# One GpSimd subtraction of 128x1024 in place of four of 128x256

**Profiler page.** How to read it: one execution, slowest core, us unless ns; L and a number is a source line. 1 busy time by engine, 2 the same in 40 slices (tenths; PEclk the granted TensorE clock), 3 DMA queues, 4 the chain that set the end, 5 groups by cost and what they waited for, 6 DMA issues and landing times.

```text
span 2836.1 us, 40948 instructions
## 1 busy us (share of the span) xinstructions
PE 2756.6 (97%) x12556; PEld 2232.5 (79%) x12556; DVE 1045.5 (37%) x2021; ACT 1066.6 (38%) x1565; POOL 1284.5 (45%) x1780
## 2 busy tenths in 40 slices
PE   7899999999999999999999999999999998999999
PEld 5678888888766888888887668788888876888887
DVE  7552241221367233311137352652211376422111
ACT  5454433332356444332242222443322425433222
POOL 5415545555541445545554234235455541355455
PEclk9999999999999999999999999999999999999999
DMA  4202323222320222222325122122222220132223
GB/s 140 75 30 89 101 88 107 97 96 90 107 67 30 82 96 96 97 93 98 98 95 117 63 72 88 50 67 97 92 98 96 97 83 23 52 97 96 96 97 104
DMA packets 70583, 245.01 MB, mean 86 GB/s; under 512 B 7999, under 2 KB 9407, under 8 KB 70496
## 3 DMA queue, kind: packets, MB, share of 16 engines
q1 hardware_dynamic: 66176, 237.01, 25.6%
q10 hardware_dynamic: 4320, 6.89, 1.1%
HBM read 239.67 MB, written 4.19 MB: 86 GB/s over the span
## 4 chain that ended last, share of the span: by engine, by line
PE 87%; DVE 5%; DVEq 3%; issue 2%; ACT 1%; PEld 1%; DMA 0%; PEldq 0%; ACTq 0%; POOL 0%; SPq 0%; POOLq 0%
PE ps L695 26%; PE ps L697 26%; PE ps L696 26%; PE ps L803 3%; DVEq L1033 2%; PE ps L776 2%; PE ps L789 1%; PE ps L967 1%; PE ps L727 1%; PE ps L739 1%; PE ps L958 0%; DMA w_raw<-in_w 0%; PEldq L870 0%; PEld ps L695 0%; PEld ps L697 0%
## 5 line engine op out<-in xcount | busy, mean ns | idle before, releaser
L330 POOL TENSOR_TENSOR w_lo<-w_raw,w_hi 128x256 fp32r<-128x256 f32 x1776 | 1284.3, 754 | 1551.0 <-ACT w_hi L343 1546.0
L695 PE MATMUL ps<-a_hi,w_hi 128*128 128x512 f32 x1984 | 785.4, 396 | 13.1 <-POOL w_lo L330 12.9
L696 PE MATMUL ps<-a_lo,w_hi 128*128 128x512 f32 x1984 | 775.7, 391 | 0.0
L697 PE MATMUL ps<-a_hi,w_lo 128*128 128x512 f32 x1984 | 775.3, 391 | 0.0
L343 ACT ACTIVATE w_hi<-w_raw 128x1024 fp32r<-128x1024 f32 x444 | 466.9, 1052 | 509.2 <-PE ps L697 480.6
L695 PE MATMUL ps<-b_hi,w_hi 128*128 128x512 f32 x1376 | 546.1, 397 | 6.3 <-DVE x L1186 5.1
L697 PE MATMUL ps<-b_hi,w_lo 128*128 128x512 f32 x1376 | 537.5, 391 | 0.0
L696 PE MATMUL ps<-b_lo,w_hi 128*128 128x512 f32 x1376 | 537.1, 390 | 0.0
L695 PEld LDWEIGHTS ps<-a_hi,w_hi 128*128 128x128 f32 x1984 | 374.8, 189 | 95.4 <-DVE a_lo L1044 11.7
L696 PEld LDWEIGHTS ps<-a_lo,w_hi 128*128 128x128 f32 x1984 | 374.7, 189 | 80.7 <-issue 4.1
L697 PEld LDWEIGHTS ps<-a_hi,w_lo 128*128 128x128 f32 x1984 | 374.5, 189 | 79.0
(11 more groups left out here) (255 smaller groups left out, 2248.0 us busy)
## 6 DMA issues: line engine op xcount, KB each, us to landing
w_raw<-in_w SPq DMA_DIRECT2D x444, 512.0 KB, 3.3
x<-in_x SPq DMA_DIRECT2D x4, 512.0 KB, 7.3
bias_rows<-bias_row ACTq DMA_DIRECT2D x1, 2048.0 KB
out_t<-x SPq DMA_DIRECT2D x8, 256.0 KB, 4.1
bias<-bias_rows ACTq DMA_DIRECT2D x1, 1536.0 KB, 7.3
lp<-in_lp ACTq DMA_DIRECT2D x2, 407.5 KB, 3.4
kt_tab<-in_kt_tab ACTq DMA_DIRECT2D x2, 256.0 KB, 3.9
diff<-in_diff ACTq DMA_DIRECT2D x1, 448.0 KB
```

Source lines behind the costliest of these rows:

```text
L330: lo = nc.gpsimd.tensor_tensor(w_lo[:, j, at:at + 2 * P], w_raw[:, j, at:at + 2 * P], w_hi[:, j, at:at + 2 * P].bitcast(F32), ALU.subtract)
L695: nc.tensor.matmul(out, w_h, hi, start=first, stop=False)
L696: nc.tensor.matmul(out, w_h, lo, start=False, stop=False)
L697: return nc.tensor.matmul(out, w_l, hi, start=False, stop=last)
```

**Timings so far.**

| what | value |
|---|---|
| median of 3 runs (lowest to highest) | 2839.41 us (2837.84 to 2843.96) |
| profiled execution: its own time, its span | 2837.84 us, 2836.1 us |
| TensorE busy | 2756.6 us, 97% |
| VectorE busy | 1045.5 us, 37% |
| ScalarE busy | 1066.6 us, 38% |
| GpSimd busy | 1284.5 us, 45%, 1780 instructions |
| granted TensorE clock, mean | 0.993 of full speed |
| chain that ended last | PE 87%, DVE 5%, DVE's sequencer 3%, issue 2%, ACT 1% |

**Computes.**

```python
# first block, for each of 2 layers
h = rms_norm(x, g_mix[l])
proj = h @ w_in[l]
...  # pooling, latent attention and gated recurrence
x = x + merged @ w_out[l]
h = rms_norm(x, g_ffn[l])
x = x + jnp.square(jax.nn.relu(h @ w_ff1[l])) @ w_ff2[l]
# second block: retention with windowed attention, then axial attention
x = x + y
h = rms_norm_2(x, norm_mlp[layer])
x = x + jnp.square(jax.nn.relu(h @ w_mlp_up[layer])) @ w_mlp_down[layer]
```

**Patch.** For each weight unit GpSimd made w_lo with four subtractions of 256 columns each, and raised the semaphore after the last. Now it makes it with one subtraction of 1024 columns, which raises the same semaphore. The waits ahead of it stay.

```diff
                     pool.wait_ge(unit_done, q * RING + j - RING + 1 + START)
-                    for at in range(0, 8 * P, 2 * P):
-                        lo = nc.gpsimd.tensor_tensor(w_lo[:, j, at:at + 2 * P], w_raw[:, j, at:at + 2 * P],
-                                                     w_hi[:, j, at:at + 2 * P].bitcast(F32), ALU.subtract)
-                    lo.then_inc(lo_ready, 1)
+                    nc.gpsimd.tensor_tensor(w_lo[:, j, :], w_raw[:, j, :], w_hi[:, j, :].bitcast(F32),
+                                            ALU.subtract).then_inc(lo_ready, 1)
```

**Predicted.** TensorE was taken to bound the kernel, hardly waiting for GpSimd in the long stretches. From 2839.4 us, 1.5 gained by joining and 9 lost in seven VectorE drains gave 2847 us, 0.27% slower, between 2836 and 2860.

**Outcome.** Slower: a run takes 0.83% more time than it did.

The changed kernel takes 2865.16 us (median of 4 runs, 2863.56 to 2868.92) against 2840.36 us for the kernel before (median of 4, 2837.84 to 2843.96). The ratio is 1.0083, with a 95% interval of 1.0068 to 1.0097: 24.8 us, or 0.8%, slower. The forecast was 2847 us and its range ended at 2860.

The account below looks back on a forecast made before the run.

Parts of the forecast that it names:

- Joining saves GpSimd's starts: On each weight unit: three starts fewer at 0.2 us, 2.4 us a unit, mostly idle time; 1.5 us of the span gained.
- VectorE waits for a whole subtraction: In the norms, VectorE waits for GpSimd's current subtraction: up to 2.4 us where it waited up to 0.75.
- The rival in which GpSimd lets VectorE in midway: A longer GpSimd instruction blocks VectorE no longer than a short one: 2838 us; chances 0.42 same, 0.08 faster.
- Such a norm loses some 1.5 us more: Norm at 412 us: four products took 1.86 us, not 1.16; with longer waits such a norm loses some 1.5 us more.
- Only seven drains of VectorE are concerned: In the chain of waits: seven VectorE drains of 1.6 to 2.1 us, at 1.3 us each, cost 9 us.
- Drains that already held more waits lose less: Among the seven drains, those of 2.1 us already held more waits, hence 1.3 us each rather than 1.5.

**Why the prediction missed: the mechanism was right, the sum of what it costs was not.**

The main cause: a VectorE operation with two inputs in SBUF, or one like the small products that scales one SBUF input by a scalar, stands still until the GpSimd subtraction that is running has ended, and the change made one subtraction 2402 ns long instead of 754. In the norms and mixers, where TensorE waits for chains of such operations, that cost 24.8 us (2840.4 to 2865.2), with what TensorE lost by its clock in these stretches. Shown by length: subtractions of 8, 128, 256, 512 and 1024 columns gave 2802.7, 2823.7, 2838.5, 2856.5 and 2865.2 us (with 8, the rest of w_lo is left as it was). Shown by place: with long subtractions in the feed-forward parts alone the kernel took 2839.9 us against 2838.5.

1. *Joining saves GpSimd's starts, at an estimated 0.2 us each, and this is worth about 1.5 us at the start and the end.* Right. A start costs some 205 ns, the first matmul came 1.6 us earlier, and the last subtraction of the span took 2.34 us where the four short ones took 2.76. None of it counts against the rest, since GpSimd was waiting for work 55% of the span.

2. *VectorE waits for a whole subtraction.* Right. Of four small products of VectorE in the norm at 412 us two had met a short subtraction each, at 0.49 us; now one met a long one, at 2.1 us. The longest such product grew from 779 to 2454 ns, while one that met nothing kept its 0.28 us. The rival in which GpSimd lets VectorE in midway falls with this.

   The Trainium skill, page "SBUF — State Buffer", section "Who interferes with whom", names a port pair that GpSimd shares with VectorE, which whoever comes first holds for its whole instruction. VectorE takes part in it with two inputs in SBUF, where the GpSimd instruction reads SBUF, or in a mode that uses two ports. The trace agrees on both sides. A VectorE operation with two SBUF inputs and 16 columns took 2.17 us where it takes 0.17, and an operation with one of its two inputs in PSUM (L1126) never changed:

```profile
L1126 DVE SCALAR_TENSOR_TENSOR work<-ps,rstd x128: 691/692/693, 422.6 to 2816.0; 128x512 f32<-128x512 f32 x128
```

   The line gives shortest, median and longest in the changed kernel: 128 operations within 2 ns, though 108 of them began while a subtraction ran.

3. *Such a norm loses some 1.5 us more, as its products had lost 0.7 us before.* Right in kind, wrong in size: the four norms ahead of the feed-forward parts lost 1.1 us each, because the long wait of 2.1 us replaced two short ones of 0.49. The 0.7 us came from four products of 0.29 us one behind the other; four free ones overlap and take 0.87 us, so 1.0 us was lost before.

4. *Only seven drains of VectorE are concerned, at 1.3 us each, 9 us in all.* This is the step that failed, in its size and in what it left out. A drain ends when VectorE's earlier operations have ended, and the seven were taken from the chain of waits because there a wait was plain to see. TensorE's waits behind these seven grew by 13.0 us: 1.1 at each of the four norms ahead of the feed-forward parts, and 2.1, 2.8 and 3.6 us at three norms in the mixers, at two of which VectorE operations ahead of the small products were held up too. Its other waits, which the sum put at nothing, grew by 6.1 us on balance: some grew, as by 4.2 us behind the sums of the windows in pooling and by 4.3 us in windowed attention, others shrank. Among VectorE's operations that took longer there are the scan of the recurrence (2288 ns on the mean, 1462 before) and the scaling of the probabilities of windowed attention (788 instead of 524 ns with 384 columns). TensorE's busy time, which the sum put at nothing too, grew by 10.1 us (point 6). With 1.6 us gained at the start and 0.4 at the end this is the 27.2 us by which the profiled span grew.

5. *Drains that already held more waits lose less.* Wrong: the four norms with drains of 1.6 us lost 1.1 us each, and the three norms with drains of 2.1 us lost 2.1, 2.8 and 3.6. In the norm at 771 us two long subtractions followed each other, three products took 4.90 us, and the drain of 2.10 us became 4.85.

6. *TensorE's clock was not in the sum.* TensorE ran at half speed for 43.0 us before and 72.2 after, for the most part in or behind its waits for VectorE. That is up to 14.6 us of the 27.2 us between the two profiled spans, and TensorE's busy time grew by 10.1 us, 8.3 of them in matmuls at half clock; the rest, 17.1 us, is time not busy. How much of the loss would be left if the clock had stayed up was not tried.

The loss also levels off with length: going from 256 to 512 columns cost 18 us, from 512 to 1024 only 7 to 9 (24.8 less 18.0, each beside its own runs of the kernel before, or 2865.2 less 2856.5). The norm at 412 us shows a reason, as one long wait stands where there were two short ones. VectorE's 2021 operations can be set one by one beside those of the kernel with nearly no subtraction. With subtractions of 256 columns 133 of them took over 0.25 us longer than in that kernel, 56 us in all; with 1024 columns 58 did, 88 us in all: fewer meetings, each longer.

**What to carry to other kernels.**

An engine that is idle half of the time can still set the pace, by what it holds while it works: before joining GpSimd's instructions to save starts, ask which VectorE operations on TensorE's path can meet one, count every one of them and not just those that the chain names as long, and allow for what TensorE's clock loses behind the longer waits. Where GpSimd has time to spare, try shorter instructions: with eight subtractions of 128 columns for each unit in place of four of 256, 1776 became 3552, GpSimd's busy time grew by 316 us, and the kernel became 14.8 us faster. Long instructions belong where VectorE is off the path, where they cost nothing here (2839.9 us, against 2838.5 without them).

**What was not expected of the hardware.**

- A 16-column operation of VectorE took 2.17 us instead of 0.17 beside a subtraction of 2.40 us: it ended 0.02 us behind the subtraction, so what it lost is what was left of that, whatever its own size.
- The kernel that was taken as the base paid up to 35.8 us for GpSimd's subtractions: with nearly none of them it took 2802.7 us, though GpSimd's wait for work was 1551 us of its span.
- In the changed kernel, waits of 2.4 and 6.4 us of TensorE for VectorE near 30 us went together with at least 6.7 us at half clock, so that a wait is paid partly a second time.
